# A hybrid decoder layer on eight cores: the order of its transfers, a second landing of the value slabs, pointwise products in fp32, a seventh pair of slots

### What does this kernel compute?

```
mod = silu(c) @ ada_w + ada_b                 # 6 x 1024: shift, scale, gate, twice
h   = modulate(rms_norm(x), sh1, sc1)
q, k, v, g_out, a_lr, u = split(h @ w_in)
log_a = log_sigmoid(a_lr @ w_alpha + b_alpha) / 16
o = gla_chunked(q, k, v, log_a)               # S_t = diag(exp(log_a_t)) S_{t-1} + k_t^T v_t ; o_t = q_t S_t
o = rms_norm(o) * silu(g_out)
u = u_val * sigmoid(u_gate)
u = causal_depthwise_conv(u, width 31)
u = silu(group_norm(u)) @ conf_pw_w + conf_pw_b
x = x + gt1 * (concat([o, u]) @ w_out)
h = modulate(rms_norm(x), sh2, sc2)
z = causal_depthwise_conv(h @ w_up, width 3)
x = x + gt2 * ((silu(z_gate) * z_val) @ w_down)
return rms_norm(x)
```

### Which lines change?

It has four parts.

- `STREAM`: the g slabs go ahead of the first x rows, six modulation rows follow these, and from then on a pair of raw entries comes behind both rows of a tile: xt i, x i, two entries. The value and pointwise slabs are part of that sequence. On ScalarE, `token_stats(n+1)` moves behind `km(n-1)`.
- Value slabs twice: they land in `raw` for the projection, and again in `plain` 4, 5, 0 and 1 (`v32`) for the first state, once the xt rows there are used. Their raw buffers come free with the low halves.
- Pointwise: four fp32 products per slab from `raw` and `conv` directly, no splits of slab or input. ScalarE writes the high half of the result from PSUM, VectorE computes the low half from PSUM.
- A seventh pair of slots, laid over `wk_s`, which is free after tile 13. The slots of the `out` slabs and of the channel mixer are dealt anew.

```
-SLABS = ... ("v", 4), ("pw", 4), ("out", 8)
+SLABS = ... ("v", 4), ("out", 8)
-        ... ("pw", 0): 0, ("pw", 1): 1, ("pw", 2): 5, ("pw", 3): 4, ("out", 0): 0, ("out", 1): 1, ("out", 2): 2, ...
+        ... ("out", 0): 6, ("out", 1): 2, ("out", 2): 5, ("out", 3): 3, ("out", 4): 4, ("out", 5): 0, ("out", 6): 1, ("out", 7): 6}
-    SLOT[SLABS[_s]] = (2, 3, 5, 4, 0, 1)[(_s - SLAB["gate", 0]) % 6]
+    SLOT[SLABS[_s]] = (2, 5, 3, 4, 0, 1, 6)[(_s - SLAB["gate", 0]) % 7]
...
-STREAM += SLABS[:2] + [("wk", 0)] + SLABS[2:6] + [("xt", 0), ("x", 0)] + SLABS[6:8] + [("xt", 1), ("x", 1), SLABS[8]]
-_ada = list(range(16, 40))
+STREAM += SLABS[:2] + [("wk", 0)] + SLABS[2:9] + [("xt", 0), ("x", 0), ("xt", 1), ("x", 1)] + [("ada", 16 + _i) for _i in range(6)]
+_later = [("ada", _m) for _m in range(22, 40)] + [("v", _i) for _i in range(4)] + [("pw", _i) for _i in range(4)]
 for _i in range(2, NPRE):
-    STREAM += [("xt", _i), ("ada", _ada.pop(0)), ("x", _i), ("ada", _ada.pop(0))]
-STREAM += [SLABS[_s] for _s in range(SLAB["v", 0], SLAB["gate", 0])]
+    STREAM += [("xt", _i), ("x", _i)] + _later[:2]
+    _later = _later[2:]
+STREAM += _later + [("v32", 0), ("v32", 1), ("out", 0), ("v32", 2), ("v32", 3)] + [("out", _i) for _i in range(1, 8)]
...
+                if kind == "v32":
+                    sp.wait_ge(sem["a_done"], NPRE - 3 + i)
+                    b = buffer(name)
+                    sp.dma_start(plain[b][:, :], a["win"][4 + i]).then_inc(slab_in[b], 16)
+                    continue
...
-                    if old[0] == "v":
-                        sp.wait_ge(sem["s0_done"], 1)
...
             pe.wait_ge(sem["v_ready"], 4)
+            for i in range(HEADS):
+                pe.wait_ge(*arrived(("v32", i)))
...
-            pins = (pin_hi, pin_lo)
-            for i in range(2):
-                project(("pw", i), front, range(4), pins, ready=[("pin_lo", k + 1) for k in range(4)])
+            def pointwise(i):
+                pe.wait_ge(*arrived(("pw", i)))
+                pe.wait_ge(*home_free(("pw", i)))
+                for k in range(4):
+                    pe.wait_ge(sem["gn_silu"], k + 1)
+                    last = mm(home(("pw", i), OUTW), raw_of(("pw", i))[:, k * P:(k + 1) * P], conv[:, k, :], start=(k == 0), stop=(k == 3))
+                last.then_inc(sem["pw_done"], 1)
...
             for n in range(NPRE + 1):
-                if n + 1 < NPRE:
-                    token_stats(n + 1)
                 if n:
...
+                if n + 1 < NPRE:
+                    token_stats(n + 1)
                 if n < NPRE:
...
             def point_split(i):
-                dve.wait_ge(sem["pw_out"], i + 1)
-                split(h_hi[:, 4 + i, 0:OUTW], h_lo[:, 4 + i, 0:OUTW], p_out[:, i, :], "p", i + 1)
+                dve.wait_ge(sem["p_hi"], i + 1)
+                V.scalar_tensor_tensor(h_lo[:, 4 + i, 0:OUTW], home(("pw", i), OUTW), v("pw_b", i), h_hi[:, 4 + i, 0:OUTW].bitcast(F32),
+                                       ALU.add, ALU.subtract).then_inc(sem["p_lo"], 1)
```

More of the change, by code:

```diff
@@ L74 @@
 NW = len(WHOLE)
-SLABS = [("uv", 3)] + [(n, i) for n, m in (("q", 2), ("k", 2), ("g", 4), ("v", 4), ("pw", 4), ("out", 8)) for i in range(m)]
+SLABS = [("uv", 3)] + [(n, i) for n, m in (("q", 2), ("k", 2), ("g", 4), ("v", 4), ("out", 8)) for i in range(m)]
 for _i in range(HT):
@@ L109 @@
         STREAM.append(("ada", 39 + SLABS[_s][1]))
-RAW = [n for n in STREAM if n[0] not in ("whole", "wk", "xt", "x")]
+RAW = [n for n in STREAM if n[0] not in ("whole", "wk", "xt", "x", "v32")]
 ENTRY = {n: e for e, n in enumerate(RAW)}
@@ L128 @@
         HI[_s], LO[_s] = ("pool", "dve") if _n[0] == "gate" else ("act", "pool")
-    elif _n[0] == "pw" or _n[0] == "out" and _n[1] not in (3, 5, 7):
+    elif _n[0] == "out" and _n[1] not in (3, 5, 7):
         HI[_s], LO[_s] = "act", "pool"
@@ L276, in buffer @@
                 return i
+            if kind == "v32":
+                return (4, 5, 0, 1)[i]
             return (0 if kind == "xt" else 2) + i % 2 + 4 * (i % NT // 2)
         def arrived(name):
+            if name[0] == "v32":
+                return slab_in[buffer(name)], 16 * (5 if name[1] < 2 else 6)
             if name[0] in ("whole", "xt", "x"):
@@ L410, in _ @@
                 nc.gpsimd.tensor_tensor(acck[:, :], acck[:, :], kn[n % 2][:, :], ALU.add).then_inc(sem["acck"], 1)
-            for s in range(SLAB["pw", 0], len(SLABS)):
+            for s in range(SLAB["out", 0], len(SLABS)):
                 if s == SLAB["val", 0] + 2:
@@ L674, in _ @@
                     last = mm(ps[7][:, i * P:(i + 1) * P], kh[:, k, i // 2 * P:(i // 2 + 1) * P],
[L675 removed]
+                              plain[buffer(("v32", i))][:, k * P:(k + 1) * P], start=(k == 0 and i == 0), stop=(k == KD - 1 and i == HEADS - 1))
             last.then_inc(sem["s0_done"], 1)
             chunk_products(0, NCH - 1).then_inc(sem["kv_done"], 1)
[L679 to L681 removed]
+            def pointwise(i):
[5 more added lines that the diff above has]
+                last.then_inc(sem["pw_done"], 1)
+            pointwise(0)
+            pointwise(1)
             def outputs(t, dst, hp):
@@ L705, in _ @@
             last.then_inc(sem["o_done"], 1)
-            for i in range(2, 4):
-                project(("pw", i), front, range(4), pins)
+            pointwise(2)
+            pointwise(3)
             p_ready = [None] * 4 + [("p_lo", k + 1) for k in range(4)]
@@ L982, in point_out @@
             def point_out(i):
-                act.wait_ge(*through(("pw", i)))
-                A(p_out[:, i, :], home(("pw", i), OUTW), ACT.Identity, bias=v("pw_b", i)).then_inc(sem["pw_out"], 1)
+                act.wait_ge(sem["pw_done"], i + 1)
+                A(h_hi[:, 4 + i, 0:OUTW], home(("pw", i), OUTW), ACT.Identity, bias=v("pw_b", i)).then_inc(sem["p_hi"], 1)
             point_out(0)
             point_out(1)
+            through_split(("out", 2))
             log_exp()
@@ L996, in _ @@
                     point_out(2 + head // 2)
-            splits(SLAB["out", 2] + 1)
+            through_split(("out", 3))
             for head in range(HEADS):
@@ L1265, in split @@
                 V.tensor_tensor(lo, src, hi.bitcast(F32), ALU.subtract).then_inc(sem[name + "_lo"], 1)
-            for i in range(4):
-                dve.wait_ge(sem["gn_silu"], i + 1)
-                split(pin_hi[:, i, :], pin_lo[:, i, :], conv[:, i, :], "pin", i + 1)
             dve.wait_ge(sem["kv_done"], 1)
```

29 lines of the change are left out of this document (16 added, 13 removed).

### What did one profiled run look like?

One profiled execution on the slowest core, in us unless ns is written; L12 is line 12 of the kernel. 1 busy time (PEld: TensorE's weight loads), 2 busy tenths in 40 slices (PEclk: granted clock), 3 DMA queues, 4 the chain that ended last, 5 costly groups with the idle time before them and its releaser, 6 DMA issues.

```text
span 596.9 us, 8132 instructions; the slowest of 8 cores (583.3 to 596.9 us)
## 1 busy us (share of the span) xinstructions
PE 500.9 (84%) x3076; PEld 442.9 (74%) x3076; DVE 390.7 (65%) x651; ACT 218.8 (37%) x432; POOL 187.1 (31%) x133
## 2 busy tenths in 40 slices
PE   3599979868778777767998769499999999999994
PEld 2378868556556555546897759399999999999993
DVE  1666672944455555556314278779999999888864
ACT  6114533422322223214445244254242344434434
POOL 1426700111111111111113134723544556465412
PEclk9699989798877878778999679789999999999998
DMA  7999268133333434327002525405665766545202
GB/s 216 337 341 313 81 215 278 70 142 141 139 128 108 136 118 150 115 94 281 1 1 89 230 71 160 138 20 174 251 219 205 268 243 201 206 150 203 71 1 71
DMA packets 27415, 95.18 MB, mean 159 GB/s; under 512 B 3297, under 2 KB 4594, under 8 KB 27122
## 3 DMA queue, kind: packets, MB, share of 16 engines
q1 hardware_dynamic: 27378, 94.68, 45.9%
HBM read 93.62 MB, written 1.05 MB: 159 GB/s over the span
## 4 chain that ended last, share of the span: by engine, by line
PE 55%; DVE 25%; DMA 12%; ACT 4%; issue 2%; SPq 1%; DVEq 0%; POOL 0%; ACTq 0%
PE ps L584 10%; DMA raw<-in_ada 9%; PE ps L440 9%; PE ps L442 8%; PE ps L441 8%; DVE w_lo L1046 8%; DVE arena L1063 6%; PE ps L484 5%; PE ps L561 2%; DVE arena L1386 2%; PE ps L571 2%; DVE arena L1119 2%; PE ps L572 2%; DMA resid<-in_xw 1%; PE ps L674 1%
## 5 line engine op out<-in xcount | busy, mean ns | idle before, releaser
L440 PE MATMUL ps<-h_hi,w_hi 128*128 128x258 f32 (+1 forms) x520 | 152.4, 293 | 19.4 <-DVE h_lo L1359 8.3
L442 PE MATMUL ps<-h_hi,w_lo 128*128 128x258 f32 (+1 forms) x520 | 149.2, 287 | 0.0
L441 PE MATMUL ps<-h_lo,w_hi 128*128 128x258 f32 (+1 forms) x520 | 149.2, 287 | 0.0
L1046 DVE TENSOR_TENSOR w_lo<-raw,w_hi 128x1024 fp32r<-128x1024 f32 x60 | 117.2, 1983 | 16.9 <-ACT w_hi L786 16.8
L1063 DVE SCALAR_TENSOR_TENSOR arena<-raw,c_row 128x1024 f32<-128x1024 f32 x48 | 65.7, 1368 | 91.7 <-DMA raw<-in_ada 90.8
L378 POOL TENSOR_TENSOR w_lo<-raw,w_hi 128x1024 fp32r<-128x1024 f32 (+1 forms) x31 | 75.8, 2448 | 146.6 <-ACT w_hi L786 146.6
L440 PEld LDWEIGHTS ps<-h_hi,w_hi 128*128 128x128 f32 x520 | 100.6, 193 | 22.7 <-issue 9.0
L441 PEld LDWEIGHTS ps<-h_lo,w_hi 128*128 128x128 f32 x520 | 100.9, 194 | 0.2
L442 PEld LDWEIGHTS ps<-h_hi,w_lo 128*128 128x128 f32 x520 | 100.9, 194 | 0.0
L786 ACT ACTIVATE w_hi<-raw 128x1024 fp32r<-128x1024 f32 (+1 forms) x69 | 68.1, 1021 | 19.1 <-DMA raw<-in_win 11.1
L584 PE MATMUL ps<-km,plain 128*128 128x256 f32 x224 | 65.7, 451 | 0.0
(11 more groups left out here) (174 smaller groups left out, 690.6 us busy)
## 6 DMA issues: line engine op xcount, KB each, us to landing
raw<-in_ada SPq DMA_DIRECT2D x48, 512.0 KB, 7.2
raw<-in_wup SPq DMA_DIRECT2D x44, 512.0 KB, 4.9
raw<-in_wdown SPq DMA_DIRECT2D x22, 512.0 KB, 4.2
plain<-in_xt SPq DMA_DIRECT2D x14, 512.0 KB, 6.5
plain<-in_xp SPq DMA_DIRECT2D x14, 512.0 KB, 3.9
raw<-in_win SPq DMA_DIRECT2D x13, 512.0 KB, 7.7
raw<-in_wout SPq DMA_DIRECT2D x8, 512.0 KB, 9.9
plain<-in_win SPq DMA_DIRECT2D x7, 512.0 KB, 18.2
```

The lines of the kernel that those rows point to most:

```text
L440: mm(dst, wh, xh, start=start, stop=False)
L441: mm(dst, wh, xl, start=False, stop=False)
L442: return mm(dst, wl, xh, start=False, stop=stop)
L1046: V.tensor_tensor(w_lo[slot][:, 0:n], raw_of(SLABS[s])[:, 0:n], w_hi[slot][:, 0:n].bitcast(F32), ALU.subtract).then_inc(sem["lo_dve"], 1)
```

### How fast was the old version?

| | us |
|---|---|
| median of 3 runs (606.19 to 610.5) | 607.26 |
| the profiled execution | 598.89 |
| its span, core 2, the slowest | 596.9 |
| spans of the eight cores | 583.3 to 596.9 |
| TensorE busy in it | 500.9 |
| VectorE busy in it | 390.7 |
| ScalarE and GpSimd busy in it | 218.8 and 187.1 |

### Faster or slower?

The edit saved 10.7% of the run time.

| | before | after |
|---|---|---|
| median of the timed runs, us | 606.7 (603.6 to 610.5) | 546.8 (540.3 to 552.8) |
| ratio, with its 95% interval | 1 | 0.893 (0.886 to 0.900) |
| the profiled execution, us | 598.9 | 540.3 |
| its span, us | 596.9 | 537.7 |

The change takes 60 us off the median, some 10%. The forecast was 531 with a range of 518 to 550: the sign and most of the size came, 16 us of it did not. In two of the four timed runs a pair of cores reached spans of 549 to 550, which is why the median stands above the profiled execution. The ratio of 0.893 is taken from the fast runs alone (540.3 and 541.3 us after), and the medians give 0.901.

What follows compares the result with a forecast made beforehand. The prediction took modulation rows queued behind waiting x rows to bound the loop, 6 us of each 15.7 us round. Savings of 64.7 + 3.0 + 4.7 + 3.6 = 76.0 took 607.3 to 531 us, range 518 to 550.

Steps and rivals of the forecast that it cites:

- order of the transfers: Loop: with no modulation row late, ten rounds take 92.5 us instead of 157.15, 64.7 us saved.
- second landing: Behind the loop: raw buffers come free earlier, so the outputs of the first state start 3.0 us sooner.
- clock of the outputs: Outputs behind the first state: run at 2.4 GHz instead of 1.2, after a shorter hole, 4.7 us saved.
- pointwise in fp32: From the end of the outputs to the first product on `p_lo`: 6.1 us instead of 9.7, 3.6 us saved.
- seventh pair of slots: Last stage: neither VectorE nor TensorE waits for a slot, so nothing gained; between -5 and +2.
- (a): Loop: VectorE becomes the bound, 9.9 us a round, ten rounds cost 6.5 more, 538 us; chance 0.12.
- (c): Loop: TensorE's clock stays at 0.83, 11.1 us a round, +19, 550 us; chance 0.07.
- (b): Loop: x rows set the pace, landing priced at 12 us, +16, 547 us; chance 0.06.
- distance of 8.4 us: Whole time: the runs' median of 607.3 lay 8.4 above the profiled execution's 598.9; the forecast kept that distance.
- (d): Loop: hand-overs leave 2 us holes, clock stays at 1.2 GHz, 18.5 us a round, 624 us; chance 0.02.
- (e): Loop: a modulation row is still late because its own buffer is held, 607 us; chance 0.02.

Runs made afterwards that it cites:

- order_only_zero: The kernel before with only the new order of transfers and the token_stats move, inputs zero: 534.15 us (533.9 to 534.4).
- after_zero: The changed kernel with all inputs but the small tables set to zero: 523.15 us (522.9 to 524.1).
- pw_only_zero: The kernel before with only the pointwise products in fp32, without the splits around them, inputs zero: 597.95 us (595.5 to 600.4).

### Why was the prediction right, and where it was not?

"In the place" is from the state's first product to the first that waits for `p_lo`; "in the time" is the difference of two medians.

| term of the sum | forecast | measured on zeros |
|---|---|---|
| order of the transfers | 64.7 | 64.6 |
| second landing, with the clock of the outputs | 7.7 | 5.3 in the time; 6.0 to 7.8 in the place on seven cores |
| pointwise in fp32 | 3.6 | 5.7 in the time, seventh pair included; 2.9 in the place |
| seventh pair of slots | 0 | 0.4, not told from 0 |
| all together | 76.0 | 75.6 |

- **The time.** 546.8 lies in the range, but outside the 519 to 540 that had two thirds of the chances. It is in the range because that was drawn to 550 for the rivals (a) to (c). That it falls beside the 547 of (b) is chance: no x row was late.
- **The loop.** Right: the cause (a transfer behind a waiting one in the same queue), the round (9.25 against 9.24 on core 2), and TensorE as what is late next. The price held because it was taken from rounds of the same kernel that lacked the wait. In order_only_zero and after_zero the ten rounds take 91.4 to 92.4 us on every core.
- **Second landing.** Right in the start (6.5) and in the outputs at full clock. Mis-sized by 2.4 us in the time: the state starts later with it, by 1.35 us on core 1 and 0.1 to 2.3 on the eight, and that was not in my working.
- **The clock of the outputs.** The 4.7 came (5.1 us instead of 9.6), but the reason for it, that 1.4 is nearer to 1.2 than to 2.1, takes the length of the hole as what decides, and these runs don't bear that out. The new hole of 1.18 left the clock at 1.00; but in order_only_zero a hole of 3.82 us did too, on core 2 (first group of the outputs in 0.60), while one of 3.74 on core 2 of pw_only_zero did not (0.98).
- **Pointwise.** The time has more than the 3.6, the place somewhat less. This miss and that of the second landing have opposite signs, and so the sum of 76.0 comes nearer to 75.6 than its two small terms do to theirs.
- **The argument against rival (c)** is what failed: "the round of tile 13 had 1.00, and 1.00 held for 90 us in the last stage". Those were rows of one profiled execution. They showed that a full TensorE can have 1.00 on both dies. They did not show that it always has, and I gave the rival 0.07. The sign set for it, a granted clock under 0.9 in the loop, came on cores 4 to 7. In place of a steady clock the runs show 0.81 for 160 to 162 us on the cores that hold real data, in one part of the kernel or another, and in some runs not at all on a pair. Where it falls into the loop it costs what (c) priced for a round: 11.0 us, against the 11.1 worked out there. It covers only the first six of the ten rounds and a part of the seventh, and so the ten take 104.04 us on core 7 instead of 92.35: 11.7 more, where (c) had 19.
- **The page behind (c).** The peak-current limiter of the Trainium skill (TensorE: Matmul & The Clock Gate), by which the clock goes to 13/16 and which depends on the data, was weighed and set aside. The trace agrees with its figure (0.81) and with its dependence on data: 523 us on zeros, 540 and more on real ones. It doesn't agree with three loaded cores as the condition, if zeros don't count as load, as two with real data beside six on zeros had it, nor with holding as long as the load lasts, as core 7 came back to 1.00 at 195 us with the same products going on. The rival as a steady state of the whole execution would have been too dear in the loop of core 2, which had 1.00.
- **The distance of 8.4 us** between the profiled execution and the median was kept as if it belonged to the kernel. On zeros the kernel before took 598.8, the same as its profiled execution on real data, and its medians on real data go from 599.2 to 606.7. It should have stood as an uncertainty. That it is the lower clock too is likely by the 70 of 88 spans named above; the clocks of the runs at 606.7 are not on record. 522.9, which is my sum taken from the profiled execution, is the time on zeros to 0.3 us, and real data add 17 to 24 us.
- **Rivals (a), (b), (d), (e)** did not come: VectorE waits for TensorE in the loop and not the other way, no x row is late, nothing stays at 1.2 GHz, and no modulation row is in the chain of the loop.

What stays open: which pair gets the stretch in which part of an execution, why it ends after 160 to 162 us with TensorE still full, and how much of it the kernel before has. Its profiled execution has no stretch at 0.81, although its last stage has the same products; most of its cores had a lower mean clock in other runs, of which no trace was kept. That its TensorE waits 6 us of 15.7 in each round of the loop may matter; no run tested it.

### What carries over to other kernels?

In a queue that works in order, look at what stands behind each transfer that waits, and not only at the waiting one: moving the rows behind ten waiting ones was worth 64.6 us, all other parts 11. Take the price of a round without the wait from a round of the same kernel that hasn't got it, and then ask whether the engine that becomes full there keeps its clock on real data; a row that shows 1.00 in one execution says that it can, not that it will. To measure such a change apart from the clock, time both kernels on zeros.

### What did the runs show of the hardware that was not expected?

The granted clock goes in pairs. In the kernel after, cores 0 and 1, 2 and 3, 4 and 5, 6 and 7 have nearly the same stretches at 0.81 and the same spans. By the mean clock of a pair the spans over its runs are:

| mean clock of the two cores | spans, us |
|---|---|
| 0.967 to 0.973 (no stretch) | 517 to 521 |
| 0.909 to 0.921 (one of 160 to 162 us) | 528 to 539 |
| 0.865 to 0.872 (no trace of one) | 549 to 550 |

A stretch costs 10 to 20 us, more when it covers the loop (core 7: 18.0 us later than core 2 at the `kk` of tile 12), less in the mixer, where VectorE is nearly as full. In the four traces of the kernel after and its variants with real data the cores whose stretch begins at 35 us have spans of 537 to 541, those with a later one (from 255, 275 or 318 us) 530 to 532. Its length is the same within 2 us in all of them, though the work differs: on core 7 TensorE is busy for 154 of the 160 us, on core 2 for 149. An estimate for the third row: one stretch takes the mean clock from 0.97 to about 0.915, and 0.865 is twice that, so these cores had two. The slowest of four pairs sets the time, so the median of this kernel on real data says as much about the clock as about the kernel.

The state's products take 7.41 us whether they read the slabs from `plain` or from `raw`. Whether the second landing of 2 MB is itself the cause of their later start (0.1 to 2.3 us) was not tested.
